# Decoder layer on one core: the first FFN pair computed in float32 from transposed x, with the RMS factor applied behind the product

## The diff under test

It concerns the start. The host hands x over transposed as well (`xT`, with ffn1_norm as columns beside it), the first pair's weights in pieces in order of use (`first_rows`), and all large weights laid out so that each load is one contiguous run per partition. The first pair's products are plain float32 matmuls of weighted, transposed x with the raw weights (`first_product`), without splits and without transposes of x. The row factor (1/rms) is applied to their results, in the silu's scale and in the multiplication. For the later pairs, which need the normalised h with features on partitions, the factor is brought into row form by a product of ones with a diagonal matrix, and h is formed and split from it. Squares are summed over tiles on VectorE and over partitions by a product with ones. The load of w2 of pair 0 now stands behind the gate and up loads of pair 1, and x itself is loaded at the end of FFN 1. Slots and semaphore counts are adapted. Parts of the diff that only do that, and the like layouts for the mixer's weights, are left out below.

```diff
+def by_pairs(w):
+
+    return w.reshape(KD, P, FI, 2 * P).transpose(2, 1, 0, 3).reshape(FI * P, 2 * HALF)

+def by_row_pairs(w):
+
+    return w.reshape(-1, 2, P, D).transpose(0, 2, 1, 3).reshape(-1, 2 * D)

+def by_first_rows(w1, w3):
+
+    both = np.stack([w1[:, 0:2 * P], w3[:, 0:2 * P]]).reshape(2, KD // 2, 2, P, 2, P)
+    return both.transpose(4, 1, 3, 0, 2, 5).reshape(-1, 4 * P)

+def by_columns_of_x(x, norm):
+
+    xT = x.reshape(TT, P, KD, P).transpose(3, 0, 2, 1).reshape(P, TT * D)
+    return np.concatenate([norm.reshape(KD, P).T, xT], axis=1)

...
+        xT_raw = [mix_w[:, KD:KD + D], x[:, 1, :]]
+        xT_raw = [v.rearrange("p (k l) -> p k l", k=KD) for v in xT_raw]
+        xT = normed[:, :, 0:D].rearrange("p t (k l) -> p t k l", k=KD)
+        sqT = x_tok[:, :, :].rearrange("p t (k l) -> p t k l", k=KD)
+        h_rows = x[:, :, :].rearrange("p t (k l) -> p t k l", k=KD)
+        first_rows_w = [v.rearrange("p (b w k c) -> p b w k c", b=4, w=2, k=2) for v in (raw_even, raw_odd)]
...
+            eng.dma_start(dst, (w1s, w3s)[kind][n][bass.ts(i, P), :]).then_inc(raw_loaded[s], 16)
 
         def mix_load(eng, u):
...
+            for j in range(3):
+                xT_load(sp, j)
+                load_rows(0, j)
+            load_rows(0, 3)
+            for b in range(2):
+                load_rows(1, b)
             sp.dma_start(cst[:, C_ID:C_ID + P], consts[:, C_ID:C_ID + P]).then_inc(ident_loaded, 16)
-
-            def load_rows(odd, kind, low):
-                src = (w1s, w3s)[kind][0].rearrange("(k p) f -> p k f", p=P)[:, 4 * low:4 * low + 4, odd * P:(odd + 1) * P]
-                sp.dma_start(rows_src(odd, kind, low), src).then_inc(rows_loaded[odd][kind][low], 16)

-            for low in range(2):
-                for kind in range(2):
-                    load_rows(0, kind, low)
-            for kind in range(2):
-                load_rows(1, kind, 0)
-            load_x(1, 0)
-            load_x(1, 1)
-            for kind in range(2):
-                load_rows(1, kind, 1)
+            for b in range(2, 4):
+                load_rows(1, b)
+            for j in (3, 4):
+                xT_load(sp, j)
 
...
+                    w2_load(0, 0, 0, False)
+                    sp.wait_ge(pair_done, 2)
...
+                    sp.wait_ge(hT_ready, 4)
+                    sp.dma_start(x[:, :, :], x_in.rearrange("(t p) d -> p t d", p=P)).then_inc(x_loaded, 16)
...
+            def first_square(t, j):
+
+                half = slice(4 * j, 4 * j + 4)
+                for load in ((0, 1), (2,), (3,), (4,))[2 * t + j]:
+                    act.wait_ge(xT_loaded[load], 16)
+                act.activation(sqT[:, t, half, :], xT_raw[t][:, half, :], ACT.Square, scale=D ** -0.5).then_inc(sq_ready, 1)
+
+            def first_mean(t):
+
+                act.wait_ge(first_means, t + 1)
+                act.activation(mean_sq[:, t:t + 1], bank[:, 3, t:t + 1], ACT.Identity, bias=eps[:, :]).then_inc(row_mean_ready, 1)
+
+            def first_h_hi(t, j):
+
+                half = slice(4 * j, 4 * j + 4)
+                act.wait_ge(h_ready, 2 * t + j + 1)
+                act.activation(hT_hi[:, half, t * P:(t + 1) * P], h_rows[:, t, half, :], ACT.Copy).then_inc(hT_hi_ready, 1)
 
...
+                dst = pair_places(n, t)[0].rearrange("p (j c) -> p j c", j=2)
+                if n == 0:
+                    act.wait_ge(rstd_ready, t + 1)
+                    ins = act.activation(dst, g, ACT.Silu, scale=rstd[:, t:t + 1])
+                else:
+                    ins = act.activation(dst, g, ACT.Silu)
+                ins.then_inc(pair_silu_ready, 1)
 
...
-                left_hi(n, 0, 0)
-                pair_silu(n, 0)
                 if n == 0:
+                    ffn_hi(n, 1, 0, 0)
+                    pair_silu(n, 0)
+                    for j in range(2):
+                        first_h_hi(1, j)
+                    ffn_hi(n, 1, 0, 1)
+                    pair_silu(n, 1)
+                    left_hi(n, 0, 0)
                     corner_hi(n, 0, 0)
-                    act.wait_ge(pair_used, 1)
-                    ffn_hi(n, 1, 0, 0)
+                    sums_hi_part(n, 0)
+                    sum4_hi(n, 0)
                 else:
+                    left_hi(n, 0, 0)
+                    pair_silu(n, 0)
                     act.wait_ge(half_used, 42)
                     ffn_hi(n, 1, 0, 1)
                     sum4_hi(n, 0)
                     corner_hi(n, 0, 0)
-                sums_hi_part(n, 0)
-                if n == 0:
-                    sum4_hi(n, 0)
-                pair_silu(n, 1)
-                if n == 0:
-                    ffn_hi(n, 1, 0, 1)
-                else:
+                    sums_hi_part(n, 0)
+                    pair_silu(n, 1)
                     act.wait_ge(pair_used, 2)
                 ffn_hi(n, 1, 1, 0)
...
-            act.dma_start(norm_rows[ROW:ROW + 1, :], norms[0].rearrange("(a d) -> a d", a=1)).then_inc(norm_loaded[0], 16)
-            first_square(0, 0)
-            first_scale(0)
-            for kind in range(2):
-                rows_hi(0, kind, 0)
-            norm_hi(0, 0)
-            for kind in range(2):
-                rows_hi(0, kind, 1)
...
+            act.wait_ge(eps_ready, 1)
+            act.activation(no_use[:, :], eps[:, :], ACT.Square)
+            for j in range(2):
+                first_square(0, j)
+            first_mean(0)
+            for j in range(2):
+                first_h_hi(0, j)
+            for j in range(2):
+                first_square(1, j)
+            first_mean(1)

...
-            def first_weigh(t):
-
-                dve.wait_ge(norm_spread, 1)
-                left = slice(0, 512)
-                dve.tensor_tensor(normed[:, t, left], x[:, t, left], bank[:, 2, :], ALU.mult).then_inc(first_weighed, 1)
-
-            def rows_lo(odd, kind, low):
-                slot, order = ffn_half(0, 0, odd, kind)[1], 2 * odd + kind + 1
-                dve.wait_ge(hi_ready if low else top_hi_ready, order)
-                return dve.tensor_tensor(rows_part(w_lo[:, slot, :], low), rows_src(odd, kind, low),
-                                         rows_part(w_hi[:, slot, :].bitcast(f32), low), ALU.subtract)
+            def first_weigh(t, a, b):
+
+                for load in {(0, 0): (0,), (0, 2): (1,), (0, 4): (2,), (1, 0): (3,), (1, 4): (4,)}.get((t, a), ()):
+                    dve.wait_ge(xT_loaded[load], 16)
+                dve.tensor_tensor(xT[:, t, a:b, :], xT_raw[t][:, a:b, :],
+                                  norm_cols[:, a:b].unsqueeze(2).to_broadcast([P, b - a, P]), ALU.mult).then_inc(xT_ready, 1)
+
+            def first_sum(t):
+
+                dve.wait_ge(sq_ready, 2 * t + 2)
+                for half in (4, 2, 1):
+                    low, high = sqT[:, t, 0:half, :], sqT[:, t, half:2 * half, :]
+                    ins = dve.tensor_tensor(low, low, high, ALU.add)
+                    if half > 1:
+                        step(ins)
+                ins.then_inc(sums_of_squares, 1)
+
+            def first_diagonal(t):
+
+                dve.wait_ge(ident_loaded, 16)
+                dve.wait_ge(rstd_ready, t + 1)
+                dve.tensor_scalar(diagonal[:, t, :], ident, rstd[:, t:t + 1], None, ALU.mult).then_inc(diagonal_ready, 1)
+
+            def first_h(t, j):
+
+                half = slice(4 * j, 4 * j + 4)
+                dve.wait_ge(row_rstd_done, t + 1)
+                dve.tensor_tensor(h_rows[:, t, half, :], xT[:, t, half, :],
+                                  bank[:, 2, t * P:(t + 1) * P].unsqueeze(1).to_broadcast([P, 4, P]), ALU.mult).then_inc(h_ready, 1)
+
+            def first_h_lo(t, j):
+
+                half, part = slice(4 * j, 4 * j + 4), slice(t * P, (t + 1) * P)
+                dve.wait_ge(hT_hi_ready, 2 * t + j + 1)
+                dve.tensor_tensor(hT_lo[:, half, part], h_rows[:, t, half, :], hT_hi[:, half, part].bitcast(f32),
+                                  ALU.subtract).then_inc(hT_ready, 1)
 
...
-                gu_tok, s = (v[:, t, 0:2 * P].rearrange("p (j c) -> p j c", j=2) for v in (normed, z_silu))
+                s, gu_tok = (v.rearrange("p (j c) -> p j c", j=2) for v in pair_places(n, t))
                 u = bank[:, t, :].rearrange("p (j c) -> p j c", j=2)[:, :, P:2 * P]
-                dve.tensor_tensor(gu_tok, u, s, ALU.mult).then_inc(pair_gu_ready, 1)
+                if n == 0:
+                    ins = dve.scalar_tensor_tensor(gu_tok, u, rstd[:, t:t + 1], s, ALU.mult, ALU.mult)
+                else:
+                    ins = dve.tensor_tensor(gu_tok, u, s, ALU.mult)
+                ins.then_inc(pair_gu_ready, 1)
 
...
             def first_pair(n):
 
-                if n == 1:
-                    ffn_lo(n, 1, 0, 0)
-                pair_sums(n, 0, 0)
-                pair_sum4(n, 0, 0)
-                pair_mul(n, 0)
+                ffn_lo(n, 1, 0, 0)
                 if n == 0:
-                    ffn_lo(n, 1, 0, 0)
```

(133 more changed lines are left out.)

178 lines of the change are left out of this document (59 added, 119 removed).

## The computation

```
def rms_norm(x, w):
    y = x * rsqrt(mean(x * x, axis=-1) + 1e-6)
    return y * w
def swiglu(h, w1, w3, w2):
    return (silu(h @ w1) * (h @ w3)) @ w2        # w1, w3: 1024 x 2816, w2: 2816 x 1024

h = rms_norm(x, ffn1_norm)
x = x + 0.5 * swiglu(h, w1, w3, w2)              # FFN 1
h = rms_norm(x, mix_norm)
proj = h @ w_in                                  # the mixer begins
...
```

## Where the time went without the edit

| what | value |
|---|---|
| median of 3 runs (lowest, highest) | 535.15 us (535.13, 535.68) |
| span of the profiled execution | 533.5 us |
| busy: PE, DVE, ACT | 524.2 us (98%), 451.9 us (85%), 375.6 us (70%) |
| chain that ended last | PE 87%, ACT 5%, DMA 3%, DVE 2% |
| moved by DMA in the whole | 99.68 MB, mean 187 GB/s |
| moved by DMA in the first 23 us | 7.15 MB, mean 311 GB/s |
| 0 to 6 us: PE, DVE, ACT busy | 4.90, 2.21, 2.06 us |
| 6 to 12 us: PE, DVE, ACT busy | 4.76, 5.53, 5.69 us |
| 12 to 16 us: PE, DVE, ACT busy | 3.42, 2.85, 3.32 us |
| 16 to 22 us: PE, DVE, ACT busy | 6.00, 4.51, 5.13 us |
| 28 to 34 us: PE, DVE, ACT busy | 6.00, 5.78, 3.77 us |
| 80 to 100 us: PE, DVE, ACT busy | 20.00, 18.88, 13.93 us |

### Profiler output for the unedited kernel

One profiled execution on the slowest core, in us unless ns is written; L12 is line 12 of the kernel. 1 busy time (PEld: TensorE's weight loads), 2 busy tenths in 40 slices (PEclk: granted clock), 3 DMA queues, 4 the chain that ended last, 5 costly groups with the idle time before them and its releaser, 6 DMA issues.

```text
span 533.5 us, 8948 instructions
## 1 busy us (share of the span) xinstructions
PE 524.2 (98%) x3085; PEld 456.2 (86%) x3085; DVE 451.9 (85%) x717; ACT 375.6 (70%) x639; POOL 60.6 (11%) x102
## 2 busy tenths in 40 slices
PE   8999999999999999999999999999999999999995
PEld 6998888888889879998888788899888888888894
DVE  6898999999999884877788756779899999999975
ACT  6866677667677574767997864676577776776754
POOL 1002000000000300442532102000000000000015
PEclk9999999999999999999999999999999999999999
DMA  9877656587565546567635254427655676555602
GB/s 266 313 237 246 181 177 213 177 255 236 177 215 179 178 115 208 161 214 250 238 118 199 79 165 152 158 80 238 215 186 169 218 236 218 173 167 168 219 2 79
DMA packets 69965, 99.68 MB, mean 187 GB/s; under 512 B 1941, under 2 KB 55393, under 8 KB 69938
## 3 DMA queue, kind: packets, MB, share of 16 engines
q1 hardware_dynamic: 68336, 94.48, 54.7%
q0 software_dynamic: 1456, 4.59, 2.6%
q10 hardware_dynamic: 146, 0.27, 0.1%
HBM read 98.27 MB, written 1.06 MB: 186 GB/s over the span
## 4 chain that ended last, share of the span: by engine, by line
PE 87%; ACT 5%; DMA 3%; DVE 2%; issue 1%; SPq 1%; POOL 0%; POOLq 0%; ACTq 0%; DVEq 0%
PE bank L2093 22%; PE bank L2119 15%; PE bank L1946 12%; PE bank L2096 11%; PE bank L1948 11%; PE bank L1947 11%; DMA raw<-in_w_in 2%; ACT decay L1110 1%; ACT w_hi L724 1%; PE bank L2199 1%; DMA x<-in_x 1%; SPq L448 1%; ACT xbc L1128 1%; PE bank L2388 1%; DVE w_lo L1286 0%
## 5 line engine op out<-in xcount | busy, mean ns | idle before, releaser
L1286 DVE TENSOR_TENSOR w_lo<-raw,w_hi 128x1024 fp32r<-128x1024 f32 x126 | 153.8, 1224 | 30.6 <-ACT w_hi L724 30.2
L724 ACT ACTIVATE w_hi<-raw 128x1024 fp32r<-128x1024 f32 x126 | 130.5, 1052 | 14.3 <-PE bank L1948 10.2
L2093 PE MATMUL bank<-hT_both,w_hi 128*128 128x512 f32 x512 | 127.7, 391 | 0.1
L2093 PEld LDWEIGHTS bank<-hT_both,w_hi 128*128 128x128 f32 x512 | 93.8, 188 | 22.5 <-issue 3.1
L2096 PEld LDWEIGHTS bank<-hT_both,w_lo 128*128 128x128 f32 x512 | 69.8, 190 | 5.1
L2096 PE MATMUL bank<-hT_both,w_lo 128*128 128x256 f32 x512 | 71.4, 282 | 0.0
L909 ACT ACTIVATE conv_acc<-bank 128x512 f32<-128x512 f32 x64 | 38.4, 599 | 42.4 <-PE bank L2096 42.4
L1946 PE MATMUL bank<-w_hi,hT_both 128*128 128x512 f32 (+1 forms) x176 | 66.0, 375 | 1.3 <-DVE hT_both L1381 0.9
L1946 PE MATMUL bank<-hT_both,w_hi 128*128 128x256 f32 x224 | 63.8, 285 | 0.0
L1948 PE MATMUL bank<-w_hi,hT_both 128*128 128x512 f32 (+1 forms) x176 | 63.6, 361 | 0.0
L1947 PE MATMUL bank<-w_lo,hT_both 128*128 128x512 f32 (+1 forms) x176 | 63.5, 361 | 0.0
(11 more groups left out here) (308 smaller groups left out, 962.1 us busy)
## 6 DMA issues: line engine op xcount, KB each, us to landing
raw<-in_ffn_w SPq DMA_DIRECT2D x54, 1024.0 KB, 5.4
raw<-in_w_in SPq DMA_DIRECT2D x16, 1024.0 KB, 5.6
kv_tok<-in_ffn_w SPq DMA_DIRECT2D x10, 1024.0 KB, 6.0
raw<-in_w_out SPq DMA_DIRECT2D x6, 1024.0 KB, 4.9
x<-in_x SPq DMA_DIRECT2D x4, 256.0 KB, 3.9
kv_tok<-in_ffn_w SPq DMA_DIRECT2D x4, 256.0 KB, 5.0
z_silu<-in_ffn_w SPq DMA_DIRECT2D x4, 256.0 KB, 5.4
norm_w<-cs_heads POOLq DMA_DIRECT2D x2, 512.0 KB, 6.0
```

The source lines that it names most:

```text
L724: act.activation(by_tile(dst) if columns else dst, src, ACT.Copy).then_inc(hi_ready, 1)
L1286: dve.tensor_tensor(lo, src, hi, ALU.subtract).then_inc(half_ready, 1)
L2093: pe.matmul(bank[:, GU_BANK, :], w_cols(slot, k)[0], hT_both[:, k, :, :].rearrange("p j l -> p (j l)"), start=k == 0, stop=k == KD - 1, sk ...
```

## Timing with the edit

Change in run time: +1.5%.

The changed kernel took 543.73 us in the median (541.91 to 544.24, 4 runs), the kernel before 535.39 us beside it: the ratio is 1.0148, with a 95% interval of 1.0131 to 1.0165. It is slower by 8.3 us.

A forecast was written before the change was run, and what follows sets the result against it. TensorE, busy 98% of the span, was taken as the bound. A start near 4 us, 16.5 us of products and 8.4 us of VectorE gave 28.6 us, the down product 0.7 to 1 us earlier: 534.2 us, range 532.4 to 536.2.

The forecast's parts named there:

- the gate of pair 1: First split product after the first pair's products: predicted some 2.8 us earlier than its 23.13 us, right at their end.
- nothing but the start matters: Whole kernel: TensorE is hardly ever idle from its first FFN product on, so only the start can give time.
- the price of a float32 product: First pair's products of 256 columns: four at 0.9 us and 28 at 0.46 us, together 16.5 us.
- The strongest way to a slower kernel: First pair: float32 products at 0.55 us each and a clock rising later end at 23 us; kernel takes 537.2 us.
- the sum of products: First pair on TensorE: a start near 4 us plus 16.5 us of products gives an end near 20.3 us.
- VectorE's work behind the products: From the first pair's products' end: silu, multiplication, sums and lows take about 8.4 us with hops, ending at 28.6 us.
- The wait of about 2 us on TensorE: Ahead of pair 0's down product: TensorE idles about 2 us.
- the gain of 0.7 to 1 us: Pair 0's down product: starts some 0.7 to 1 us earlier than the 29.31 us before.

## Looking back

### Why the prediction was wrong

The forecast was 534.2 us with a range of 532.4 to 536.2 us; 543.73 us were measured against 535.39 us.

**The main cause.** The change takes the split of the first pair's weights away from VectorE and ScalarE, but puts a chain through three engines in its place: load of the transposed x, squares, sum, mean, factor, row form, h, its low part. In it the squares and sums of the second half of x stand behind the h of the first half, so that half's mean (the small product with ones that the factor needs) leaves TensorE only at 19.24 us. Behind the mean come 15.7 us, the same within 0.1 us in five traces: 3.3 us for the factor and its row form, which stands behind six products in TensorE's queue, and then 12.3 us of VectorE without a pause (h, its low part, low parts of weights, the sums over w2), up to the low part of the activations on which the down product of pair 0, the first product with w2, waits. Before, w2's sums began at 17.11 us, beneath the first pair's products; now they begin at 28.10 us. The down product starts at 34.97 us in place of 29.31 us, 5.7 of the 6.6 us by which the traces differ.

Shown by runs: with the second half's squares and sums put ahead of the first half's h the kernel took 539.39 us, and with the second half of x also loaded earlier 538.86 us; the trace of the latter has the mean 2.3 us and the down product 2.4 us earlier. With w2 of pair 0 also loaded earlier and two of its sums moved into VectorE's idle time it took 537.08 us, and the stretch from the mean to the down product fell from 15.6 to 14.5 us. Together that is 6.7 of the 8.3 us, by order alone, with every product of the change in place; 1.1 us of it, by the traces, is the clock that no longer fell behind the wait (below). The remaining 1.7 us (ratio 1.0029, 1.0019 to 1.0039) are not explained run by run. In that kernel's trace most of the delay is there ahead of the gate of pair 1 (the next pair's first product): it starts at 25.15 us in place of 23.13 us before, behind a wait of 1.62 us for h, and the loop over the later pairs at 42.4 us in place of 39.9.

**Right: nothing but the start matters.** From the start of the loop over the later pairs, the kernel before needs 493.6 us to its end and the changed kernel 492.9; in the six traces of its variants it is 492.9 to 493.2 us. With the contiguous weights the median from issue to landing of a 1 MB load was about 4.8 us in place of 5.4, and no more than those 0.7 us can be their gain there.

**Right: the price of a float32 product,** taken as 0.46 us of 256 columns; seven took 3.19 us, and the first four took 3.69 us, as the 0.9 us each said. The row from which the 0.46 was read (2.1 us for two products of 512 columns) gives 0.52 us, so the figure was nearer to the truth than its source. The strongest way to a slower kernel was seen in this price, and that is not where it came from: with 16 of the 32 products left out, the products ended at 24.5 us in place of 25.5, the gate and the down product stood where they were (26.93 and 35.26 us, against 26.62 and 34.97), and the kernel took 541.31 us, 2.4 us less of 8.3.

**Wrong: the sum of products was taken as their end.** This was the step that failed, and it fixed the sign. A start near 4 us plus 16.5 us of products gave 20.3 us for the end of the first pair's products, and VectorE's work was hung on that end. They ended at 25.5 us. The products themselves took 16.6 us, as summed. The start was 1 us later (4.99 us), and in the queue of TensorE stand the mean and the row form of each half, whose operands come from the other engines: 2.34 us of wait for the second mean, 0.72 us for the third piece of x, and 0.8 us for the four small products themselves. The prediction had counted none of these. Only TensorE's work was followed, while the path ran through ScalarE and VectorE; what the second half's factor waits for was not asked.

**Wrong in place: the gate of pair 1.** It was put right behind the products. It needs the low part of the second half's h, which VectorE makes after a weight's low part and a multiplication, 1.08 us after the products' end.

**Right in kind, short by 0.9 us: VectorE's work behind the products.** 8.4 us were given from the end of the products to the end of the activations' low part; it was 9.3 us (25.5 to 34.8). The low part of the second half's h, 1.20 us, was not in that sum. The wait of about 2 us on TensorE was foretold and measured, 1.91 us. But since this work ends so late, the wait came on top; with two sums over w2 moved ahead it disappeared, and the kernel became 1.8 us faster. Also, the gain of 0.7 to 1 us that was forecast for the down product asks a little more than the working gives: 28.6 us against 29.31.

**Missed: the clock.** The new wait cost more than its length. After TensorE had idled 1.91 us (33.06 to 34.97 us) the granted clock was 0.50 from 36 to 38 us and 0.70 from 38 to 40 us, and the loop over the later pairs began 7.3 us late where the down product had been 5.7 us late. Nine filler products in the idle time kept the records of the down product at 0.39 us in place of 0.63, and 1.1 us of those 1.6 were back. The fall is not certain: with the second half's squares ahead and its load earlier, a wait of 1.90 us in the same place was followed by a clock of 1.00 and records of 0.40 us. Behind a wait of 1.90 us there was a fall in the trace with the longer warm-up and none in this one, and what decides it is not shown. With twice the warm-up a fall also came behind the wait of 2.34 us for the mean (10 records in 3.74 us in place of 2.40), and the kernel took 543.93 us.

**Open: the last 1.7 us between the medians and the traces.** The changed kernel's trace is of its shortest execution, 541.91 us; the other three took 543.5 to 544.2 us and have no trace. Other traces of nearly the same kernel show two things of that size. In two of them the records from about 10 us on ran at half the rate until 13 to 16 us, 3.75 us for 8 records in place of 1.96; the granted clock reads 1.00 there, and the first half's mean stands behind these records. In the one with the longer warm-up the fall behind the second mean put the gate 2.0 us later. The mean granted clock of the executions hints that both occur: 0.994 in the profiled one, 0.994 in that of 544.24 us, but 0.990 in that of 543.55 us and 0.992 in that of 543.92 us. That is likely and not shown. The kernel before varied by less than 0.6 us beside the changed kernel.

### What to carry to other kernels

When an operation is moved behind a product, or a factor behind a sum, write down for each engine's queue what now stands ahead of it, and follow the last input (here the second half of x) through all the engines, not the sum of TensorE's products alone. Work that an engine did while TensorE was busy with other products is not free to move: look at where that engine is busy without a pause ahead of a product that waits for it, for there the work is added to the wait (here the three sums over w2 are 2.6 of VectorE's 12.3 us). Small products whose operands other engines make should stand where these operands are surely ready, and a wait of 2 us in TensorE's queue is to be priced with the stretch at a lower clock that followed it here in three traces of four (1.1 us).

### What the runs showed of the hardware

- A wait of about 1.9 us on TensorE ahead of the down product was followed by some 3 us at a granted clock of 0.50 in three traces (the changed kernel, squares ahead, longer warm-up) and by 1.00 throughout in a fourth (squares ahead and x's second half loaded earlier). One of 2.34 us was followed by a clock of 1.00 in the changed kernel's trace (10 records in 2.40 us) and by one of 0.50 from 21 to 24 us in the trace with the longer warm-up (3.74 us). So the same wait is not answered in the same way each time, and what decides it is not shown.
- The granted clock stands at 1.00 in the first 12 us of every trace, while in the changed kernel's trace float32 records of 256 columns there take about twice as long as a little later (8 in 3.69 us, then 8 in 1.96 us). In that stretch the column and the rate of the records don't agree; a time is to be worked out from the records.
- A plain float32 product of 256 columns costs about 0.45 us here (seven in 3.19 us), against three split products that start 0.12 us apart, 0.36 us in the kernel before: the split saved TensorE 0.09 us a product, and it cost VectorE and ScalarE a pass over the weights each (1.22 and 1.05 us for 128 x 1024).
